# Norms between w_out_2 and w_up_2: squares summed by group, the second factor from three sums and moved behind w_up_2, the first group of w_up_2 in plain fp32

**Profiler page.** How to read it: one execution, slowest core, us unless ns; L and a number is a source line. 1 busy time by engine, 2 the same in 40 slices (tenths; PEclk the granted TensorE clock), 3 DMA queues, 4 the chain that set the end, 5 groups by cost and what they waited for, 6 DMA issues and landing times.

```text
span 2796.4 us, 45480 instructions
## 1 busy us (share of the span) xinstructions
PE 2640.8 (94%) x20392; PEld 2520.0 (90%) x20392; DVE 1667.4 (60%) x1973; ACT 1156.4 (41%) x1275; POOL 10.6 (0%) x23
## 2 busy tenths in 40 slices
PE   7899999999998999999999999759699999999996
PEld 4488899899998999999999999759699999999996
DVE  4265676477786645555555668944566546655654
ACT  3332555443435434434344533233444434444442
POOL 0000000000000000000000000000000000000000
PEclk9899999999999999999999999969899999999998
DMA  9765565387875655555555554415144554454451
GB/s 373 319 244 211 211 226 198 135 295 282 306 269 190 244 184 181 183 187 186 184 183 181 181 186 146 165 47 193 60 183 181 181 181 181 181 191 173 180 196 46
DMA packets 76211, 546.90 MB, mean 196 GB/s; under 512 B 8720, under 2 KB 8848, under 8 KB 11120
## 3 DMA queue, kind: packets, MB, share of 16 engines
q1 hardware_dynamic: 73424, 533.53, 52.4%
q0 software_dynamic: 2304, 9.96, 0.9%
q10 hardware_dynamic: 288, 0.50, 0.1%
HBM read 538.72 MB, written 5.24 MB: 195 GB/s over the span
## 4 chain that ended last, share of the span: by engine, by line
PE 86%; DVE 8%; ACT 2%; DMA 2%; issue 1%; SPq 0%; POOL 0%; DVEq 0%; ACTq 0%
PE acc L267 24%; PE acc L269 24%; PE acc L271 24%; DVE cacc L1252 2%; DVE wlo L235 2%; PE acc L287 2%; PE acc L288 1%; PE acc L289 1%; DMA raw<-in_w_mod 1%; PE mp L464 1%; PE mp L288 1%; PE mp L287 1%; PE mp L338 1%; PE mp L289 1%; DVE macc L382 1%
## 5 line engine op out<-in xcount | busy, mean ns | idle before, releaser
L235 DVE TENSOR_TENSOR wlo<-raw,whi 128x1024 fp32r<-128x1024 f32 x813 | 983.1, 1223 | 838.0 <-ACT whi L225 836.7
L225 ACT ACTIVATE whi<-raw 128x1024 fp32r<-128x1024 f32 x813 | 853.0, 1059 | 1288.0 <-PE acc L271 1097.6
L267 PE MATMUL acc<-hh,whi 128*128 128x256 f32 x3616 | 1034.3, 286 | 30.2 <-DVE wlo L235 16.3
L269 PE MATMUL acc<-hl,whi 128*128 128x256 f32 x3616 | 1025.0, 283 | 0.0
L271 PE MATMUL acc<-hh,wlo 128*128 128x256 f32 x3616 | 1024.8, 283 | 0.0
L267 PEld LDWEIGHTS acc<-hh,whi 128*128 128x128 f32 x3616 | 695.4, 192 | 42.6 <-issue 23.5
L269 PEld LDWEIGHTS acc<-hl,whi 128*128 128x128 f32 x3616 | 695.6, 192 | 1.3 <-issue 1.0
L271 PEld LDWEIGHTS acc<-hh,wlo 128*128 128x128 f32 x3616 | 695.4, 192 | 0.0
L267 PE MATMUL acc<-mh,whi 128*128 128x256 f32 x2240 | 630.0, 281 | 17.0 <-DVE ml L1332 15.1
L269 PE MATMUL acc<-ml,whi 128*128 128x256 f32 x2240 | 629.2, 281 | 0.0
L271 PE MATMUL acc<-mh,wlo 128*128 128x256 f32 x2240 | 629.1, 281 | 0.0
(11 more groups left out here) (262 smaller groups left out, 1718.5 us busy)
## 6 DMA issues: line engine op xcount, KB each, us to landing
raw<-in_w_in SPq DMA_DIRECT2D x98, 1024.0 KB, 4.8
raw<-in_w_mod SPq DMA_DIRECT2D x96, 1024.0 KB, 5.1
raw<-in_w_up SPq DMA_DIRECT2D x88, 1024.0 KB, 4.8
raw<-in_w_mlp_in SPq DMA_DIRECT2D x64, 1024.0 KB, 4.8
raw<-in_w_mlp_out SPq DMA_DIRECT2D x64, 1024.0 KB, 4.8
raw<-in_w_down SPq DMA_DIRECT2D x44, 1024.0 KB, 4.8
raw<-in_w_out SPq DMA_DIRECT2D x32, 1024.0 KB, 4.8
raw<-in_w_fourier_out SPq DMA_DIRECT2D x8, 1024.0 KB, 5.1
```

The costliest lines, as they stand in the source:

```text
L225: nc.scalar.activation(whi[:, r, :], raw_slot(k)[:, 2 * GC * j:2 * GC * (j + 1)], ACT.Copy)\
L235: nc.vector.tensor_tensor(wlo[:, r, :], raw_slot(k)[:, 2 * GC * j:2 * GC * (j + 1)], whi[:, r, :].bitcast(f32), ALU.subtract).then_inc(S[" ...
L267: nc.tensor.matmul(dst, whi[:, r, cols], hi[:, kt, :], start=begin, stop=False, skip_group_check=True)
L269: nc.tensor.matmul(dst, whi[:, r, cols], lo[:, kt, :], start=False, stop=False, skip_group_check=True)
```

**Timings so far.**

| | before |
|---|---|
| time, median of 3 | 2799.69 us (2794.96 to 2799.95) |
| profiled execution, span | 2796.4 us |
| TensorE busy | 2640.8 us (94%) |
| VectorE busy | 1667.4 us (60%) |
| ScalarE busy | 1156.4 us (41%) |
| DMA | 546.90 MB, mean 196 GB/s |
| chain that ended last | PE 86%, DVE 8%, ACT 2%, DMA 2%, issue 1% |

**Reference program.**

```python
def rms_norm(x, g):
    xf = x.astype(jnp.float32)
    y = xf * lax.rsqrt(jnp.mean(xf * xf, axis=-1, keepdims=True) + RMS_EPS)
    return (y * g.astype(jnp.float32)).astype(x.dtype)

def conv_gated_mlp(h, w_up, conv_w, conv_b, w_down):
    up = h @ w_up                                   # 2048 -> 2 * 5632
    up = causal_depthwise_conv(up, conv_w) + conv_b # 3 taps over the tokens
    gate, val = jnp.split(up, 2, axis=-1)
    return (jax.nn.silu(gate) * val) @ w_down       # 5632 -> 2048

# second block, DEPTH = 1
y = jnp.concatenate([y_a, y_b, y_c], axis=-1) @ w_out[l]
x = x + rms_norm(y, norm_mix_post[l])
h = rms_norm(x, norm_ffn_pre[l])
f = conv_gated_mlp(h, w_up[l], conv_ffn_w[l], conv_ffn_bias[l], w_down[l])
x = x + rms_norm(f, norm_ffn_post[l])
```

**Modification.**

- The squares of y are summed group by group: each of the first three groups' squares is multiplied with the ones in the middle of the next group, and those of the last group, which ScalarE takes from the accumulator, right after it.
- The sum of squares of the next norm's input, x + g r y, is built as sum(x^2) + 2 r sum(g x y) + r^2 sum((g y)^2); the first was already there, the two others are formed while y is produced.
- x is updated in five jobs of 2, 2, 4, 4 and 4 tiles; the second norm's factor (one number for each token) is no longer multiplied into h but into the results of w_up_2, by one VectorE operation for each group that also frees the accumulator; convolution bias and taps then read that copy (`um1`, `um2`).
- The first group of w_up_2 uses its fp32 weights and h (`hf`) as they are, in one fp32 product for each tile, straight from the load slots ("f" in STREAM); the split of h into `hh` and `hl` is made during it.
- The memset of yT is gone; the first chunk of w_down_2 is copied in place of being added.

The diff, cut to its core:

```diff
-STREAM += "d" * (MLP_CHUNKS * 32 - 16 + 34 + 16 + 22 * 4 + 44)
...
+STREAM += "d" * (MLP_CHUNKS * 32 - 16 + 34 + 16 + 2) + "ffff" + "d" * (2 + 20 * 4 + 44)
...
-            [("yT", [P, KT, NT], f32), ("up1", [P, 4, NT], f32), ("up2", [P, 4, NT], f32)],
+            [("yT", [P, KT, NT], f32), ("up1", [P, 4, NT], f32), ("up2", [P, 4, NT], f32),
+             ("um1", [P, 4, NT], f32), ("um2", [P, 4, NT], f32), ("xy", [P, 2 * NT], f32), ("yy", [P, 2 * NT], f32)],
...
+                    elif c == "f":
+                        sp.wait_ge(S["f_used"], before.count("f"))
...
+        def plain_group(pe, st, i, h, frees, each, between):
+
+            acc_wait(pe, st, i, frees)
+            for s, k in enumerate(FSLOT):
+                slot_in(pe, k)
+                between(s)
+                for j in range(4):
+                    kt = 4 * s + j
+                    each(kt)
+                    for t in range(4):
+                        last = nc.tensor.matmul(acc[i][:, t * NT:(t + 1) * NT],
+                                                raw_slot(k)[:, j * GC + t * P:j * GC + (t + 1) * P], h[:, kt, :],
+                                                start=kt == 0 and t % 2 == 0, stop=kt == KT - 1,
+                                                skip_group_check=True)
+                last.then_inc(S["f_used"], 1)
...
             for c in range(3):
                 pairs = min(4, FT // 4 - 4 * c)
                 for p in range(pairs):
+                    if c + p == 0:
+                        load(sp, st, "w_up_2", FT, 2)
                     load(sp, st, "w_up_2", 4 * (4 * c + p))
-                    load(sp, st, "w_up_2", 4 * (FT // 4 + 4 * c + p))
+                    if c + p == 0:
+                        load(sp, st, "w_up_2", FT + 2, 2)
+                    else:
+                        load(sp, st, "w_up_2", 4 * (FT // 4 + 4 * c + p))
                 for g in range(4):
                     load(sp, st, "w_down_2", 11 * g + 4 * c, pairs)
...
-            for g in range(0, 4):
+            for n in range(4):
                 C(st)
-            all_read(act, F_OUT2)
-            norm_squares(act, 2, yT)
-            norm_root(act, 2, mp[0])
-            act.wait_ge(S["vt_ok"], 4)
-            norm_squares(act, 3, xT2)
-            norm_root(act, 3, mp[0])
-            apply_act(act, LO_MIX, [(hh, None, lambda kt: pcol("norm_ffn_pre_2", kt), None, 4 * q, 4)
-                                    for q in range(4)])
-            act.wait_ge(S["lo_ok"], LO_MIX + 4)
+                i = 1 - n % 2
+                if n < 3:
+                    act.wait_ge(acc_free[i], F_U[i] + n // 2 + 1)
+                    if n == 2:
+                        act.wait_ge(S["yq_ps"], 1)
+                    nc.scalar.activation(tiles(tmp[:, n % 2, :]), yT[:, 4 * n:4 * n + 4, :], ACT.Square)\
+                        .then_inc(S["y_sq"], 1)
+                else:
+                    group_done(act, st)
+                    act.wait_ge(S["yq_ps"], 2)
+                    for half in range(2):
+                        cols = slice(half * GC, (half + 1) * GC)
+                        nc.scalar.activation(tmp[:, 1, cols], acc[i][:, cols], ACT.Square).then_inc(S["y_sq"], 1)
+                    act.wait_ge(S["yq_ps"], 5)
+                    nc.scalar.activation(root[:, :], mp[0][:, 0:NT], ACT.Sqrt, bias=eps[:, 0:1], scale=1.0 / D)\
+                        .then_inc(S["y_rt"], 1)
+                    act.wait_ge(acc_free[i], F_U[i] + n // 2 + 1)
+                if n:
+                    act.wait_ge(S["yy_ok"], n)
+                for t in range(4):
+                    last = nc.scalar.activation(um2[:, t, :], yT[:, 4 * n + t, :], ACT.Square,
+                                                scale=pcol("norm_mix_post_2", 4 * n + t))
+                last.then_inc(S["gy_sq"], 1)
+            for i, (a, n) in enumerate(N2_JOBS):
+                act.wait_ge(S["xm_ok"], i + 1)
+                for kt in range(a, a + n):
+                    last = nc.scalar.activation(hf[:, kt, :], xT2[:, kt, :], ACT.Copy,
+                                                scale=pcol("norm_ffn_pre_2", kt))
+                last.then_inc(S["hf_ok"], 1)
+                act.wait_ge(S["hf_ok"], i + 1)
+                nc.scalar.activation(hh[:, a:a + n, :], hf[:, a:a + n, :], ACT.Copy).then_inc(S["fh_ok"], 1)
+            act.wait_ge(S["zz_ok"], 1)
+            nc.scalar.activation(root[:, :], tmp[:, 0, 0:NT], ACT.Sqrt, bias=eps[:, 0:1], scale=1.0 / D)\
...
             def ffn_pair(st, c, p, n):
 
                 for v in range(2):
-                    C(st)
-                    group_done(act, st)
-                    up = (up1, up2)[v]
+                    if n + v:
+                        C(st)
+                    act.wait_ge(acc_free[v], F_OUT2[v] + n + 2 * c + 1)
+                    up, um = ((up1, um1), (up2, um2))[v]
                     for t in range(4):
                         col = 16 * c + 4 * p + t + FT * v
                         last = nc.scalar.activation(
-                            up[:, t, :], acc[v][:, t * NT:(t + 1) * NT], ACT.Identity,
+                            up[:, t, :], um[:, t, :], ACT.Identity,
                             bias=par[:, ds(COL["conv_ffn_bias_2"] + col, 1)],
                             scale=par[:, ds(COL["conv_ffn_w_2"] + 4 * FT + col, 1)])
                     last.then_inc(S["ct_ok"], 1)
...
         @block.vector
         def _(dve):
...
-            for g in range(0, 2):
-                for b in range(2):
-                    C()
-                    group_done(dve, st)
-                    nc.vector.tensor_copy(yT[:, ds(8 * g + 4 * b, 4), :], tiles(acc[1 - b][:, :]))\
-                        .then_inc(acc_free[1 - b], 1)
...
             dve.wait_ge(S["x1_ok"], KT)
-            norm_add(2, "norm_mix_post_2", S["vt_ok"])
-            own(nc.vector.memset(yT[:, :, :], 0.0))
-            norm_rstd(dve, 3)
-            dve.wait_ge(S["rs_ok"], 4)
-            apply_dve(dve, LO_MIX, 1, [(xT2, hh, hl, 4 * q, 4) for q in range(4)])
+
+            def fold(total, part, first, sem):
+
+                flat = part[:, :, :].rearrange("p t n -> p (t n)")
+                if first:
+                    nc.vector.tensor_tensor(total[:, :], flat[:, 0:GC], flat[:, GC:2 * GC], ALU.add)\
+                        .then_inc(S[sem], 1)
+                else:
+                    own(nc.vector.tensor_tensor(total[:, :], total[:, :], flat[:, 0:GC], ALU.add))
+                    nc.vector.tensor_tensor(total[:, :], total[:, :], flat[:, GC:2 * GC], ALU.add)\
+                        .then_inc(S[sem], 1)
+
+            def product(n):
+                for t in range(4):
+                    last = nc.vector.scalar_tensor_tensor(um1[:, t, :], yT[:, 4 * n + t, :],
+                                                          pcol("norm_mix_post_2", 4 * n + t), xT2[:, 4 * n + t, :],
+                                                          ALU.mult, ALU.mult)
+                own(last)
+
+            for n in range(4):
+                C()
+                group_done(dve, st)
+                i = 1 - n % 2
+                if n == 3:
+                    dve.wait_ge(S["y_sq"], 5)
+                nc.vector.tensor_copy(yT[:, 4 * n:4 * n + 4, :], tiles(acc[i][:, :])).then_inc(acc_free[i], 1)
+                dve.wait_ge(acc_free[i], F_U[i] + n // 2 + 1)
+                if n:
+                    dve.wait_ge(S["xy_ok"], n)
+                product(n)
+                if n < 3:
+                    fold(xy, um1, n == 0, "xy_ok")
+                    dve.wait_ge(S["gy_sq"], n + 1)
+                    if n:
+                        dve.wait_ge(S["yy_ok"], n)
+                    fold(yy, um2, n == 0, "yy_ok")
+            dve.wait_ge(S["y_rt"], 1)
+            own(nc.vector.reciprocal(rstd[:, 0, :], root[:, :]))
+            for i, (a, n) in enumerate(N2_JOBS):
+                own(nc.vector.tensor_tensor(tiles(tmp[:, i % 2, 0:n * NT]), yT[:, a:a + n, :], rbc(0, n), ALU.mult))
+                for t in range(n):
+                    x = xT2[:, a + t, :]
+                    last = nc.vector.scalar_tensor_tensor(x, tmp[:, i % 2, t * NT:(t + 1) * NT],
+                                                          pcol("norm_mix_post_2", a + t), x, ALU.mult, ALU.add)
+                last.then_inc(S["xm_ok"], 1)
+            fold(xy, um1, False, "xy_ok")
+            dve.wait_ge(S["gy_sq"], 4)
+            dve.wait_ge(S["yy_ok"], 3)
+            fold(yy, um2, False, "yy_ok")
+            for i, (a, n) in enumerate(N2_JOBS):
+                dve.wait_ge(S["fh_ok"], i + 1)
+                nc.vector.tensor_tensor(hl[:, a:a + n, :], hf[:, a:a + n, :], hh[:, a:a + n, :].bitcast(f32),
+                                        ALU.subtract).then_inc(S["fl_ok"], 1)
+            dve.wait_ge(S["zz_ps"], 1)
+            r, z = rstd[:, 0, :], tmp[:, 0, 0:NT]
+            own(nc.vector.tensor_tensor(z, mp[1][:, GC:GC + NT], r, ALU.mult))
```

(124 more changed lines are left out.)

**Estimate beforehand.** TensorE was taken to bound the kernel; 45.1 - 10 - 4.7 - 5.2 - 1.7 = 23.5 us saved, less 1 us for the clock, gave 2777 us, 2768 to 2787 in 8 of 10 cases.

**Outcome.** The kernel now needs 1.2% more time.

| | before | after |
|---|---|---|
| time, median of 4 | 2799.36 us (2794.96 to 2799.95) | 2833.02 us (2828.2 to 2837.41) |
| after to before | | 1.0124 [1.0105, 1.0142] |
| profiled execution, span | 2796.4 us | 2833.6 us |
| TensorE busy | 2640.8 us | 2656.6 us |
| VectorE busy | 1667.4 us | 1691.5 us |

The account below looks back on a forecast made before the run.

Parts of the forecast that it names:

- The gap between w_out_2 and w_up_2: TensorE's standstill across two norms, 45.1 us on the path that sets the end, was estimated to become 10 us.
- its six terms: Parts of the 10 us gap: last conversion 1.1 and 1.2, copy and products 2.8, reciprocal 1.8, two tiles 1.4, scaling 1.
- The new work on TensorE: First w_up_2 group: plain products 27.7 us in place of 23.0; sums of y add 5.2, of x y and y squared 1.7.
- the late clock: On TensorE, 1 us taken off the saving for a clock that comes up later under plain products.
- About 2.6 us are spare and the operation fits: Value groups of w_up_2: VectorE's added operation, about 1.2 us, fits while TensorE uses four converted pieces, 11.5 us.
- opposite case: Operation and waits outgrow spare time by 2.5 us in 11 value groups: 27 us back, about 2804 us; slower overall 0.03.

**Why the forecast of 2777 us missed a kernel that took 2833 us.**

**Main cause.** In each value group of w_up_2 VectorE first multiplies the accumulator by the norm's factor, then waits for ScalarE's bias pass over that copy, then does its taps and products, and only then converts the next weight piece. That moment came some 3 us later than before, while TensorE used up its four converted pieces, stood for 2.5 to 2.8 us, and behind ten of the 11 value groups then ran at the lower clock for some 3 to 6 us. Gate groups added waits of 1.1 to 1.4 us. In all TensorE waited 40.0 us in 21 places for such a conversion in w_up_2 and w_down_2; before the change it never did so there. With the multiplication left out the kernel took 2774.4 us, with all of its work but two of the conversions put ahead of the last products 2772.7 us, and with the multiplication alone added to the old kernel 2852.9 us in place of 2799.5.

**The gap between w_out_2 and w_up_2: right.** The forecast put it at 10 us in place of 45.1 (its six terms add up to 9.3). It is 9.9 us (1959.76 to 1969.63 us). Summing squares by group and updating x in small jobs did what was forecast.

**The new work on TensorE: the products and sums right, the late clock too small.** A plain fp32 product was forecast at 0.43 us against 0.36 for three split ones, plus 6.9 us of sums and 1 us for a late clock. The plain group with its sums took 32.3 us, 2.9 more than the 27.7 + 1.7 of its products and sums, since the granted clock was 0.50 in its first 6 us: 2.9 us for the clock, where 1 was forecast. The trace alone gives for the whole part: from the first product of w_out_2 to the end of the first group of w_up_2 162.7 us before (1858.5 to 2021.2) and 140.5 after (1861.4 to 2001.9), 22.2 us saved, forecast 22.5. The kernel without the multiplication is 25 us faster than the one before; what the other 3 us are, no run separates.

**"About 2.6 us are spare and the operation fits": this step failed, in both of its numbers.**

- *The spare time was 0.2 us, not 2.6.* The forecast had the taps at 2139.7 us, VectorE's next conversions at 2146.7 and 11.5 us of converted pieces. 2.6 us are spare only if TensorE ends the group at about 2139.0 us, where VectorE's last conversion ends. But that conversion starts 1.2 us after TensorE has finished the group, since the last of the pieces in hand can be converted only when the group's last piece has freed its buffer. ScalarE's rows of the kernel before show the end of the group, and below them stands VectorE's conversion:

```profile
2136.72 1.06 ACT L225 ACTIVATE whi<-raw 128x1024 fp32r<-128x1024 f32 x1 [1.76 <-PE acc L271]
2137.68 1.93 ACT L882 ACTIVATE up<-acc,par 128x256 f32<-128x256 f32 x4
2137.81 1.22 DVE L235 TENSOR_TENSOR wlo<-raw,whi 128x1024 fp32r<-128x1024 f32 x1 [1.59 <-ACT whi L225]
```

  The group ended at 2136.6; four pieces last 11.5 us, to about 2148.1; VectorE's next piece was ready at 2146.71 + 1.16 = 2147.9. TensorE was never seen to wait there, and was within 0.2 us of it.

- *The operation cost 3.0 us, not 1.2.* In the lines above ScalarE's bias pass starts at 2137.68, beside VectorE's last conversion, so that VectorE waited only 0.68 us for it. Behind the multiplication it can't: it starts when the copy is there, and VectorE waits 2.21 us. Of the 3.0 us 1.2 are the operation, 1.5 this wait, and the rest, some 0.3, a longer pause between taps and products whose cause no run shows. ScalarE's rows of the kernel after:

```profile
2128.61 1.06 ACT L232 ACTIVATE whi<-raw 128x1024 fp32r<-128x1024 f32 x1 [1.76 <-PE acc L278]
2132.10 2.08 ACT L936 ACTIVATE up<-um,par 128x256 f32<-128x256 f32 x4 [2.43 <-DVE um L1460]
```

  From group end to the next piece it was 2147.9 - 2136.6 = 11.3 us before and 2142.8 - 2128.5 = 14.3 after (the group ended at 2128.5, by the same reading of the row at 2128.61 us). So 3.0 us more against 0.2 us of spare time: 2.8 us of waiting, and 2.83 were measured.

- *Gate groups were not looked at.* There, by the same reading, the group before the change ended at about 2113.6 us and four pieces lasted to 2125.1, while the next one was ready at 2122.28 + 1.16 = 2123.4: 1.6 us spare.

```profile
2114.77 1.23 DVE L235 TENSOR_TENSOR wlo<-raw,whi 128x1024 fp32r<-128x1024 f32 x1 [1.59 <-ACT whi L225]
...
2122.28 3.49 DVE L235 TENSOR_TENSOR wlo<-raw,whi 128x1024 fp32r<-128x1024 f32 x3
```

  After the change the next piece comes 2.7 us later there, so TensorE waits 1.1 us; 1.09 were measured in most gate groups.

**The clock behind the wait was left out.** The forecast's own opposite case, 27 us for 2.5 us too much in each of 11 value groups, counted only the wait of value groups. The 11 waits in them add up to 28.7 us, so that part was well sized; ten waits in gate groups add 11.3. What the clock took can be counted: in the 9 us behind a gate group's wait TensorE does 75 products, behind a value group's mostly 62 to 65. Windows of the kernel after:

```profile
2065.15:2074.15 9.00, 9.00 (x75) 9.00 (x76) 5.80 (x5) 3.48 (x5) 0.00 (x0) 1.00 0.65 233
...
2142.92:2151.92 9.00, 9.00 (x62) 9.00 (x63) 4.93 (x5) 3.47 (x4) 0.00 (x0) 0.81 0.62 234
```

Over the 11 value groups 142 products of 0.12 us are missing, 17.0 us. Waits and clock together are 57.0 us, and the multiplication cost 2833.0 - 2774.4 = 58.7. With the multiplication alone in the old kernel the same count gives 42.2 + 12.6 = 54.8 us against 53.4 measured. With the opposite case sized so it would have read 2777 + 57 = 2834 us, near the 2833 measured.

**ScalarE's pass itself is a side matter.** Its source moved from the accumulator to a copy in SBUF, and four of them take 2.08 us in place of 1.93. The Trainium skill, "VectorE: DVE Perf Modes", section "The TRN2 errata — SBUF-src ops pay a fixed extra latency per instruction", gives ScalarE 224 cycles ahead of its elements from SBUF and 172 from PSUM. The trace agrees in direction: the medians of one pass are 588 and 560 ns. The difference is 28 ns, where 52 cycles at that table's 1.2 GHz would be 43, an estimate from the page. These 0.15 us are a small part of the 3 us.

**What to carry to other kernels.**

An engine with 60% busy time can be without any slack: what counts is the time from the moment its work is released to the moment the engine that sets the end runs out of prepared pieces, and it is read from the start of the last refill on the helper that runs first, not from the next helper's row. An operation put ahead of another engine's pass costs its own duration and also the overlap that this pass had, here 1.2 and about 1.5 us. When such a chain is too long, put the refill of the critical engine's ring between its links: the same instructions in that order turned 2833 us into 2773.

**What the runs showed of the hardware.**

A single wait of 2.8 us of TensorE, in the middle of work that had kept it busy for more than 20 us, was followed by a granted clock of 0.54 for the next 3.7 us. The waits of 1.09 us in gate groups were followed by none of it: windows of the kernel after, a gate group's successor and a value group's:

```profile
2106.00:2130.00 24.00, 22.91 (x191) 22.70 (x191) 14.74 (x19) 11.17 (x13) 0.00 (x0) 1.00 0.48 176
2130.00:2158.00 28.00, 25.16 (x198) 24.96 (x197) 16.73 (x20) 11.16 (x13) 0.00 (x0) 0.94 0.41 151
```

So two waits that differ by 1.7 us differ by 3.3 us in what they cost here. The drop is not certain either. In the kernel after, the clock fell behind ten of the 11 waits of 2.48 to 2.84 us and behind none of the ten of 1.09 to 1.44. In the old kernel with the multiplication alone it fell behind nine of 11 waits of 2.57 to 2.83 us, and the same wait of 2.58 us had a granted clock of 0.63 behind it in one place and of 1.00 in another (4 us each):

```profile
2109.48:2113.48 4.00, 4.00 (x22) 4.00 (x23) 3.26 (x3) 1.25 (x2) 0.00 (x0) 0.63 0.46 145
...
2161.09:2165.09 4.00, 4.00 (x33) 4.00 (x34) 3.25 (x3) 2.05 (x3) 0.00 (x0) 1.00 0.46 150
```

What decides between the two, these runs don't say.
